# Another order of the six PSUM banks that a merge of attention groups uses, in a hybrid decoder step

## The chip, the cores and the metric

The kernel runs on one core of a Trainium2 chip. The metric is the time of one execution on the device in microseconds (us). The engines named below: PE is TensorE, DVE is VectorE, ACT is ScalarE, POOL is GpSimd, SP is the engine that issues most of the transfers. PEld is the loading of TensorE's stationary operand, which the trace lists apart from the matmuls.

## What is computed

One decoder layer for a prompt of 512 tokens and a sample batch of 8 tokens. An input projection feeds a state-space branch and an attention branch with three groups of heads (window and stride 128/1, 512/4, 2048/16); the three groups' outputs are combined with weights that come from their maxima and sums. Cut to the part around the change:

```python
outs, lses = [], []
for g, (win, dil) in enumerate(ATT_GROUPS):
    o, lse = _dilated_attn_prompt(qg, kg, vg, win, dil)      # prompt: 512 tokens
    # or: o, lse, kv_all = _dilated_attn_sample(qg, kg, vg, kv_bufs[g], win, dil)   # 8 samples, cached keys
    outs.append(o); lses.append(lse)
alpha = jax.nn.softmax(jnp.stack(lses, axis=-1), axis=-1)
o = jnp.einsum('bthdg,bthg->bthd', jnp.stack(outs, axis=-1).astype(F32), alpha)
o = o.reshape(b, t, D_ATT) * jax.nn.silu(z_att.astype(F32))
```

## The kernel before

The work of the core is one list of steps, `PLAN`, built by `plan()`. Every engine walks through the same list and does its own part of each step, in that order; semaphores join the engines. Weights come in items of 1 MB, are split by ACT (`wH`, the rounded part) and DVE (`wL`, the rest), and a projection step multiplies them with the activations as three products (high by high, high by low, low by high), in two halves of 260 columns, one PSUM bank each.

PSUM has eight banks. A `Bank` counts its uses: `take` (L329) makes PE wait until every earlier use of the bank was given back, and `free` on ACT (L1226) or DVE (L1550) gives it back after the reader has finished. PE waits in order, so whatever stands behind a `take` in the list waits as well.

The stretch of the change lies just behind the first barrier, which ends the prompt's attention. Its steps, in the order of the list:

1. `use` of the gate item `("za", 0)`: ACT takes a tanh of the two units' banks (0 and 1, then 2 and 6), DVE multiplies (L1619) and frees them. This is followed by `split` of the next item.
2. `proj` of unit 0 of `("za", 1)` on PE into banks 3 and 4, and its `use` (ACT tanh, DVE L1619, banks freed).
3. `turnq` (L800, L1794): PE turns the samples' queries in bank 5 (L806), DVE clears `qd` and copies them into it (L1795, L1799).
4. `merge` (L808, L1802): PE transposes the maxima `mst` and the sums `lst` of the three groups, four transposes of 128 columns for each of the six (group, kind) pairs (L815), each pair in a bank of its own out of `merge_banks` (L629): maxima in `merge_banks[g]`, sums in `merge_banks[NG + g]`. DVE copies them out (L1807) in the same order, maxima and sums of group 0, then of group 1, then of group 2, freeing each bank after its copy, and goes on to the merge weights (L1810 to L1826).
5. The key loop, `key` 0 to 24: `key` n turns block n of the cached keys from `ring` in bank 4 or 5 (four transposes, L833), ACT copies it to `KT`, and PE scores block n-1 against the samples' queries in bank 6 (L846: `KT` as the stationary operand of 128 by 128, two columns that move, eight instructions a block). Between one `key` and the next stands one piece of a projection, one of eight slices of the contraction: six matmuls of 260 columns (L666). The first eight pieces are unit 1 of `("za", 1)`, the next eight the `dt` item, the last eight unit 0 of `("bc", 0)`. `cm_bank` (L566) gives these the banks 2 and 3, then 0 and 1, then 2 and 3. Both banks of a unit are taken ahead of its first piece, that is, behind `key` 0 and before `key` 1.
6. ACT's exponentials for the merge (`mergeexps`, L1429) stand behind its copy of `key` 3.
7. `spread` (L823, L824: the merge weights spread over partitions), the sample's softmax (L854 to L872) and then the value loop, `value` 0 to 23 (L892: the stationary operand is 128 by 64, one column moves), with a `spread` between every few of them; then the second barrier and the state-space branch.

Of the kernel before, what the change touches and what calls it, by code (L numbers as in the profile page):

```python
# [366 lines left out]
def hybrid_kernel(nc, xT, wpack, params, consts, sel_in, state_conv, ssm_in, caches,  # L367
                  y_out, tail_out, ssmp_out, kvp_out, ssms_out, kvs_out):
    ctx = ExitStack()
    with ctx:  # L370
        def sem(name):
            return ctx.enter_context(nc.semaphore(name))

        def sb(name, shape, dt=F32):
# [153 lines left out]
        banks = [Bank(ctx.enter_context(nc.psum_tensor(f"bank{i}", [P, 512], F32)),  # L528
                      sem(f"filled{i}"), sem(f"freed{i}")) for i in range(8)]
# [96 lines left out]

            return banks[((7, 5) if i < 2 else (7, 6) if i < SPREAD_FIRST else (4, 6))[i % 2]]

        merge_banks = [banks[i] for i in (2, 6, 0, 3, 7, 1)]  # L629
        block = ctx.enter_context(nc.Block())  # L630


# [1519 lines left out]
```

How the kernel before makes its waits and increments, by code:

```python
    def take(self, pe, key):  # L329
        assert key not in self.uses, key
        if self.frees:
            pe.wait_ge(self.freed, self.frees)
        self.uses[key] = len(self.uses) + 1
        self.frees += 1
# [1 line left out]
    def full(self, eng, key):  # L337
        eng.wait_ge(self.filled, self.uses[key])
# [8 lines left out]
    def link(self, ins):  # L348
        self.n += 1
        ins.then_inc(self.sem, 1)
        self.eng.wait_ge(self.sem, self.n)
# [285 lines left out]
            def barrier():  # L637
                nbar[0] += 1
                if nbar[0] < 3:
                    pe.drain().then_inc(S["phase_ended"], 1)
                    pe.wait_ge(S["phase_ended"], 5 * nbar[0])
# [4 lines left out]
            def proj_cols(i, units, tile, kind, j):  # L646
                srcH, srcL = {"bs": (yH, yL), "ba": (oH, oL), "wo": (mH, mL)}.get(kind, (xH, xL))
                nk = SHAPES.get(kind, (KD,))[0]
                if kind == "ba":
                    pe.wait_ge(S["o_low_ready"], HP)
                for s in units:
                    bk = [cm_bank(i, s, hf) for hf in range(2)]
                    for hf in range(2):
                        if tile in (None, 0):
                            bk[hf].take(pe, ("cm", i, s, hf))
                    for k in range(nk) if tile is None else (tile,):
                        if kind == "bs" and j == 0:
                            pe.wait_ge(S["y_low_ready"], k + 1)
                            if k == 0:
                                pe.wait_ge(S["sample_y_low_ready"], 1)
```

## Time and profile before

| | |
|---|---|
| median of 3 runs | 1172.2 us (1166.47 to 1174.35) |
| profiled execution | 1172.2 us, of which 1170.4 us from its first to its last instruction (the span) |
| busy: PE / PEld / DVE / ACT / POOL | 1057.4 / 1002.3 / 693.0 / 525.9 / 238.1 us |
| mean granted TensorE clock | 0.943 of full speed |

Busy time is read against the span. Matmuls are pipelined and the ends of them are modelled, so PE's busy time is no measure of how near it is to its peak; in the timeline the distance from one start to the next is the price of an instruction, not its duration. The clock is granted at one of two levels, 1.2 or 2.4 GHz, shown as 0.50 and 1.00; a value between them is a mean over a stretch that holds both.

### The profile page before, as it was taken

To read this page: it belongs to the slowest core of one execution; us is meant where nothing else is said; L and a number is where in the kernel's file an instruction comes from. 1 tells how busy PE (TensorE), PEld (TensorE's weight loads), DVE (VectorE), ACT (ScalarE), POOL (GpSimd) and SP (SyncE) were. 2 spreads that over 40 slices of the span, in tenths; PEclk is the share of its full clock that TensorE was granted. 3 is DMA by queue.
4 is the path that set the end of the run, shared out by engine and by line. 5 is a ranking of instruction groups with operands and counts; after the bars stand their busy time and mean duration, and the time that the engine had idled before them with its cause. 6 is when DMAs were issued, how large, how long until landed. Compare 5 with 4: busy or idle time off the path is not lost.

```text
span 1170.4 us, 22371 instructions
## 1 busy us (share of the span) xinstructions
PE 1057.4 (90%) x8834; PEld 1002.3 (86%) x8834; DVE 693.0 (59%) x1082; ACT 525.9 (45%) x1266; POOL 238.1 (20%) x293
## 2 busy tenths in 40 slices
PE   3988888888989999886999999999998999599998
PEld 2988778888878889666999898998998999599998
DVE  6756465464747374346677776777764477824342
ACT  5434555464546544003545655556534666621210
POOL 0312122222222100000220221121210689500000
PEclk9998998998999999656999999999998999789999
DMA  8542235235341056254146254444556989332221
GB/s 352 217 172 109 115 147 198 73 149 213 124 166 50 25 204 239 66 177 165 75 157 264 111 218 167 164 173 160 221 227 257 358 304 368 121 146 97 85 100 46
DMA packets 30313, 198.31 MB, mean 169 GB/s; under 512 B 4537, under 2 KB 6809, under 8 KB 20705
## 3 DMA queue, kind: packets, MB, share of 16 engines
q1 hardware_dynamic: 25712, 183.35, 41.4%
q0 software_dynamic: 4496, 13.54, 3.0%
q8 instruction: 70, 1.15, 0.4%
q14 instruction: 35, 0.28, 0.1%
HBM read 180.16 MB, written 104.70 MB: 243 GB/s over the span
## 4 chain that ended last, share of the span: by engine, by line
PE 66%; DVE 14%; ACT 11%; issue 5%; DMA 2%; SPq 0%; POOL 0%; DVEq 0%; ACTq 0%; POOLq 0%
PE bank L666 36%; PE bank L700 7%; PE bank L715 6%; ACT wH L1224 3%; ACT Sx L1389 2%; DVE cacc L1628 2%; PE bank L892 2%; PE bank L846 2%; PE bank L966 1%; DVE yL L2033 1%; PE bank L984 1%; PE bank L958 1%; PE bank L1002 1%; DMA slot<-in_state_ssm 1%; DVE t L1734 1%
## 5 line engine op out<-in xcount | busy, mean ns | idle before, releaser
L666 PE MATMUL bank<-xH,wH 128*128 128x260 f32 x976 | 206.7, 293 | 10.0 <-DVEq L1551 7.0
L1607 DVE TENSOR_TENSOR wL<-w_raw,wH 128x2048 fp32r<-128x2048 f32 (+1 forms) x63 | 145.0, 2302 | 109.4 <-ACT wH L1224 107.4
L666 PE MATMUL bank<-xH,wL 128*128 128x260 f32 x976 | 197.9, 284 | 0.0
L666 PE MATMUL bank<-xL,wH 128*128 128x260 f32 x976 | 197.5, 284 | 0.0
L666 PEld LDWEIGHTS bank<-xH,wH 128*128 128x128 f32 x976 | 151.9, 191 | 17.8 <-issue 14.7
L700 PE MATMUL bank<-wH,xH 128*128 128x256 f32 x480 | 145.7, 304 | 23.1 <-DVEq L1551 10.1
L1224 ACT CAST wH<-w_raw 128x2048 fp32r<-128x2048 f32 (+1 forms) x63 | 119.1, 1891 | 96.5 <-PE bank L666 85.1
L666 PEld LDWEIGHTS bank<-xL,wH 128*128 128x128 f32 x976 | 152.0, 190 | 0.0
L666 PEld LDWEIGHTS bank<-xH,wL 128*128 128x128 f32 x976 | 151.8, 190 | 0.0
L700 PE MATMUL bank<-wL,xH 128*128 128x256 f32 x480 | 139.4, 290 | 0.0
L700 PE MATMUL bank<-wH,xL 128*128 128x256 f32 x480 | 139.3, 290 | 0.0
L700 PEld LDWEIGHTS bank<-wH,xH 128*128 128x128 f32 x480 | 95.1, 198 | 30.1 <-issue 25.6
L700 PEld LDWEIGHTS bank<-wH,xL 128*128 128x128 f32 x480 | 95.6, 199 | 0.0
L700 PEld LDWEIGHTS bank<-wL,xH 128*128 128x128 f32 x480 | 95.5, 199 | 0.0
L1165 POOL TENSOR_TENSOR t<-qn,ropeB 128x128 f32<-128x128 f32 (+1 forms) x120 | 60.7, 525 | 159.2 <-DVE qn L1730 158.6
L1628 DVE SCALAR_TENSOR_TENSOR cacc<-buf,wcv,cacc 128x544 f32<-128x544 f32 x72 | 56.5, 784 | 18.6 <-ACT cacc L1301 16.5
L715 PE MATMUL bank<-xH,wH 128*128 128x260 f32 x192 | 46.0, 313 | 15.4 <-DVEq L1551 11.2
L1389 ACT ACTIVATE Sx<-Sx,nm 128x128 f32<-128x128 f32 x96 | 37.3, 390 | 46.5 <-DVE nm L1765 31.7
L1192 POOL TENSOR_TENSOR Eb<-Eb,CT 128x512 f32<-128x512 f32 x32 | 54.0, 1708 | 11.6 <-ACT Eb L1468 11.6
L1477 ACT ACTIVATE Lb<-bank,nac 128x128 f32<-128x128 f32 x128 | 36.5, 368 | 44.0 <-PE bank L944 41.2
L666 PE MATMUL bank<-yH,wH 128*128 128x260 f32 x256 | 52.8, 288 | 3.4 <-DVE yL L2036 3.4
L666 PE MATMUL bank<-yL,wH 128*128 128x260 f32 x256 | 52.6, 287 | 0.0
(290 smaller groups left out, 2106.3 us busy)
## 6 DMA issues: line engine op xcount, KB each, us to landing
w_raw<-in_weights SPq DMA_DIRECT2D x62, 1024.0 KB, 5.1
out_kvs<-in_cache SPq DMA_DIRECT2D x16, 2044.0 KB, 11.0
ring<-in_cache SPq DMA_DIRECT2D x48, 256.0 KB, 3.1
slot<-in_state_ssm SPq DMA_DIRECT2D x16, 512.0 KB, 6.0
out_ssm_s<-slot POOLq DMA_DIRECT2D x16, 512.0 KB, 7.0
out_kvs<-in_cache SPq DMA_DIRECT2D x8, 508.0 KB, 6.5
out_kvp<-st POOLq DMA_DIRECT2D x18, 128.0 KB, 2.4
out_kvp<-vv POOLq DMA_DIRECT2D x18, 128.0 KB, 5.3
```

The source lines that it names most:

```text
L666: mm = pe.matmul(bk[hf].tile[:, 0:HALF], wslot(w, i)[:, k, s * P:(s + 1) * P], x[:, k, hf * HALF:(hf + 1) * HALF], start=(k == 0 and n == ...
L700: mm = pe.matmul(bk.tile[:, 0:HC], x[:, kk, row_columns(t)], wslot(w, i)[:, kk, :], start=(kk == 0 and n == 0), stop=(kk == KD - 1 and n = ...
L715: mm = pe.matmul(bk[hf].tile[:, 0:HALF], wslot(w, i)[:, k, unit * P:(unit + 1) * P], x[:, k, hf * HALF:(hf + 1) * HALF], start=(k == n == ...
L846: mm = pe.matmul(banks[6].tile[:, c:c + B + 1:B], KT[:, n % 2, hp, :], qd[:, q0, :], start=True, stop=True, skip_group_check=True)
L892: mm = pe.matmul(banks[7].tile[o:o + HD, hp * B + b:hp * B + b + 1], ring[:, m % RING, h * HD:(h + 1) * HD], pTs[:, g, h, b:b + 1], start= ...
L1165: ins = nc.gpsimd.tensor_tensor(o[:, :, y, :], v[:, :, 1 - y, :], rb, ALU.mult)
L1192: nc.gpsimd.tensor_tensor(Eb[:, u % 2, e, :], Eb[:, u % 2, e, :], CT[:, 0:T], ALU.mult).then_inc(S["scaled_c_ready"], 1)
L1224: return nc.scalar.copy(out, in_)
L1389: ins = A(Sx[:, n % 2, t, :], Sx[:, n % 2, t, :], ACT.Exp, bias=nm[:, n % 2, t:t + 1], accum_out=lst[:, g, t, h:h + 1])
L1477: ins = A(Lb[:, e, c, :], banks[5 + e].tile[:, c * P:(c + 1) * P], ACT.Exp, bias=nac[:, c, n:n + 1])
L1607: TT(wL[:, i % 2, 0:k * n], raw[:, i % 2, 0:k * n], wH[:, i % 2, 0:k * n].bitcast(F32), ALU.subtract)\
L1628: ins = STT(out=cacc[:, :], in0=bb[:, w:w + CONV], scalar=wcv[:, cu, w:w + 1], in1=cacc[:, :], op0=ALU.mult, op1=ALU.add)
```

## The change

One line: the order of the six banks in `merge_banks`.

```diff
-        merge_banks = [banks[i] for i in (2, 6, 0, 3, 7, 1)]
+        merge_banks = [banks[i] for i in (0, 6, 2, 1, 7, 3)]
```

Group 0's maxima and sums move from banks 2 and 3 to banks 0 and 1, group 2's from banks 0 and 1 to banks 2 and 3. Group 1 stays in 6 and 7. Nothing else is changed: the same instructions stand in the same order on every engine.

## Rows read from the trace of the kernel before

**Rows 1.** The page: the granted clock in 40 slices; the last chain by engine.
```profile
PEclk9998998998999999656999999999998999789999
PE 66%; DVE 14%; ACT 11%; issue 5%; DMA 2%; SPq 0%; POOL 0%; DVEq 0%; ACTq 0%; POOLq 0%
```

**Rows 2.** Timeline, 418 to 423 us: start, us, engine, what [idle before <-releaser].
```profile
418.77 0.60 PE L815 MATMUL bank<-con,mst 128*8 128x128 f32 x4
...
419.32 0.31 PEld L815 LDWEIGHTS bank<-con,lst 128*8 128x8 f32 x4 [0.25 <-DVEq L1551]
...
422.85 0.48 PE L666 MATMUL bank<-xH,wH 128*128 128x260 f32 x2 [0.74 <-DVEq L1551]
```

**Rows 3.** Timeline of DVE, 420 to 428 us: the merge's six copies.
```profile
421.14 0.68 DVE L1807 COPY mT<-bank 8x512 f32<-8x512 f32 x1 [0.24 <-DVE qd L1799]
...
421.97 0.68 DVE L1807 COPY lT<-bank 8x512 f32<-8x512 f32 x1
...
426.42 1.06 DVE L1807 COPY lT<-bank 8x512 f32<-8x512 f32 x1
```

**Rows 4.** Chain of waits, 425 to 472 us: start, us, what; one round, and the end.
```profile
425.04 0.82 PE bank L666 x6
425.86 0.44 PE bank L833 x4
426.30 0.79 PE bank L846 x8
...
471.81 0.42 PE bank L823
```

**Rows 5.** Stretches: us; busy PE, PEld, DVE, ACT, POOL; granted clock; DMA share, GB/s.
```profile
89.80:93.10 3.30, 2.06 (x10) 2.06 (x11) 2.23 (x6) 2.20 (x9) 1.05 (x2) 0.50 0.00 0
93.20:96.50 3.30, 3.30 (x18) 3.30 (x17) 1.25 (x3) 0.00 (x0) 1.06 (x2) 0.50 0.00 0
96.60:100.00 3.40, 3.29 (x29) 3.06 (x28) 1.04 (x3) 2.77 (x4) 0.00 (x0) 1.00 0.00 0
117.70:120.40 2.70, 0.00 (x0) 0.00 (x0) 1.24 (x5) 2.67 (x15) 0.00 (x0) 1.00 0.00 0
120.50:123.80 3.30, 2.94 (x13) 2.94 (x14) 2.21 (x4) 3.13 (x8) 1.06 (x2) 0.50 0.00 0
123.90:127.20 3.30, 2.83 (x24) 2.59 (x24) 2.66 (x4) 2.91 (x14) 1.26 (x3) 1.00 0.20 50
...
475.50:515.00 39.50, 36.38 (x457) 30.15 (x458) 12.52 (x24) 0.67 (x2) 0.00 (x0) 0.50 0.37 115
```

**Rows 6.** Busy time by stretch: the key loop (same columns).
```profile
423.00:471.00 48.00, 48.00 (x423) 48.00 (x423) 28.41 (x31) 19.35 (x30) 0.00 (x0) 1.00 0.65 226
```

**Rows 7.** Timeline of PE, 192 to 196 us, at clock 0.50.
```profile
192.25 0.64 PE L715 MATMUL bank<-xH,wH 128*128 128x260 f32 x2
192.68 0.64 PE L715 MATMUL bank<-xL,wH 128*128 128x260 f32 x2
...
194.85 0.63 PE L740 MATMUL bank<-con,st 128*128 128x128 f32 x2
195.27 0.75 PE L773 MATMUL bank<-con,Sx 128*128 128x128 f32 x4
```

**Rows 8.** Timeline of PE, 433 to 437 us, at clock 1.00.
```profile
435.47 0.41 PE L666 MATMUL bank<-xL,wH 128*128 128x260 f32 x2
435.71 0.40 PE L666 MATMUL bank<-xH,wL 128*128 128x260 f32 x2
```

**Rows 9.** Chain of waits, 488 to 549 us, at clock 0.50: narrow matmuls and spreads.
```profile
490.45 3.51 PE bank L892 x64
493.96 0.72 PE bank L823
494.68 0.43 PE bank L824
...
540.94 6.80 PE bank L908 x32
```

## The prediction

> **What bounds the kernel now.** I read the page first. The chain that ended last lies on PE for 66% of the span, with DMA at 2%, and the granted clock is near full almost everywhere except in a few slices in the middle [rows 1]. So the kernel goes with PE, and a change that costs PE time costs the kernel time, unless PE waits later for something that was not delayed. Then I read the timeline around the merge, since only its banks change. PE's transposes wait once, 0.25 us, for bank 3 to be freed by the gate's DVE work, and PE then waits 0.74 us more, behind the transposes of key block 0, until DVE's second merge copy has freed bank 3 for the projection [rows 2, 3]. Last I read the chain of waits through the key loop. It is PE without a gap: a projection piece of 0.82 us, four key transposes of 0.44, eight scoring matmuls of 0.79, in rounds of 2.05 us until the first spread at 471.81 [rows 4], all of it at full clock [rows 6].
>
> **The change part by part.** It adds and removes no instruction; it moves which bank is free when.
>
> Gain. Group 0's transposes now go to banks 0 and 1, which the gate's first unit has long freed, so the 0.25 us wait for bank 3 disappears from that place [rows 2]. Group 2's sums take bank 3 only four groups later and find it free. But nothing on DVE starts sooner: its first merge copy at 421.14 follows its own copies into `qd`, which follow the gate work [rows 3]. PE gets to key block 0 some 0.25 us sooner and has to wait at the next step anyway. I take the gain at nothing; the most it could be is 0.25 us.
>
> Loss, first term: the new wait. Behind key block 0 PE takes banks 2 and 3 for the first piece of the projection. Before, these were freed by the first two of DVE's six merge copies; now by the last two. The sixth copy starts at 426.42 and takes 1.06, so it ends at 427.48; before, PE's projection started 0.20 us after the end of the second copy (421.97 + 0.68 = 422.65, start 422.85) [rows 2, 3]. So it now starts at 427.69 instead of 422.85: **4.84 us** later. Queued behind that wait on PE are key block 1 and everything after it. No other PE work can cover it. ACT waits for PE's key blocks, and its exponentials for the merge stand behind its copy of block 3, so they come later too; DVE's merge weights follow them, but are not wanted before the first spread at the end of the loop.
>
> Loss, second term: the clock. PE is idle from about 421.9 to 427.7. In the trace an idle stretch of 2.70 us, from 117.70, was followed by clock 0.50 [rows 5]; the new one is more than 5 us long. So I expect the key loop to begin at half clock. The Trainium skill ("TensorE: Matmul & The Clock Gate", section on what is actually happening) says that the throttled state is the default and that activity releases it; the falls in this trace agree, and by its word "activity" alone the loop would soon be back at full clock, which is the first rival below.
>
> Does the clock come back inside the loop? In every return that I looked at, PE did wide matmuls back to back. After the fall near 120 us one such stretch brought it back (123.90 on). After the one near 90 us PE did ten matmuls and was busy for 2.06 of 3.30 us, and the clock was still at 0.50 in the next stretch; only after that one, which was solid projection, was it back at 96.60 [rows 5]. In the value loop PE was busy for 36.38 of 39.50 us, mostly with narrow matmuls of one moving column, with spreads of 512 columns in between (4.66 us for 64 narrow ones and a pair of spreads, of which 1.15 are wide), and the clock stayed at 0.50 throughout [rows 5, 9]. The key loop at half clock is a mix: wide work for 1.30 + 0.85 us and narrow for 1.70 us of each round (prices below). That is nearest to the stretch from 89.80, in length of wide work, and lies between it and the value loop. I take it that the clock doesn't come back until the loop ends. At full clock the same loop held it for 48 us [rows 6], but that says nothing on getting it back: the rows above speak against that. So one stall can throw the loop into a state that it doesn't leave.
>
> Prices at half clock. Wide projection matmuls: a pair of 260 columns takes 0.43 us from start to start (192.25 to 192.68), so six take 1.30; at full clock a pair takes 0.24, six 0.72, and the piece's 0.82 thus holds 0.10 of changeover, which I leave [rows 4, 7, 8]. A piece costs 0.58 more. Transposes of 128 columns: two in 0.42 us (194.85 to 195.27), four in 0.85 against 0.44: 0.41 more [rows 4, 7]. Scoring matmuls: the nearest row is L908, 32 in 6.80 us with 128-wide weights, 0.2125 each, eight in 1.70 against 0.79: 0.91 more [rows 4, 9]. Bounds for the last: nothing, if the narrow ones weren't slowed at all, and 0.91; I take 0.91, as the width of the weights is the same.
>
> From 422.85 to 471.81 there are 24 pieces, 23 key blocks turned and 24 scored: 24 x 0.58 = 13.9, 23 x 0.41 = 9.4, 24 x 0.91 = 21.8, together **45.1 us**. The first two spreads go at half clock too: the first costs 0.72 + 0.43 instead of about 0.77 until DVE starts on it, **0.4 us** [rows 4, 9]. From 475.50 on the clock was at 0.50 already, so nothing is added there. What would hide part of it: none on PE; transfers are paced by the key blocks and have more time now.
>
> Sum: 4.84 + 45.1 + 0.4 = 50.3 us. The profiled execution took 1172.2 us, which is also the median of the three runs shown, so 1172.2 + 50.3 = **1222.5 us**.
>
> **The rivals.**
>
> *The clock falls but comes back at once.* Activity of any kind in the loop would do, the narrow matmuls included. It would be back after 3.3 to 6.7 us, the lengths of the low stretches near 120 and near 90 us [rows 5]. At half clock a round costs 2.05 + 0.58 + 0.41 + 0.91 = 3.95 us, so 1.90 of every 3.95 us are lost: 1.6 to 3.2 us. Time: 1172.2 + 4.84 + 2.4 = about 1179.5. For it: the loop's PE is busy without a gap. Against it: so is the value loop's.
>
> *Only the wait.* The clock doesn't fall: 1172.2 + 4.84 = 1177.0. Against it: it fell on 2.70 us of idleness [rows 5].
>
> *Part of the loop at half clock.* The mix brings the clock back somewhere on the way, anywhere between 1180 and 1212 us.
>
> *Not slower.* The mechanism: with banks 0 and 1 free early, DVE would begin its copies early enough to have all six done when PE has turned key block 0. It pays if they end by 422.65, that is, start about 4.8 us before 421.14, at 416.3. The gain would be the waits of 0.25 and 0.74 us, time 1171.2. Against it: DVE's first copy is held by DVE's own queue (0.24 us idle before it, `qd` ahead of it), not by a bank [rows 3], and PE's first transposes for it start at 418.77 [rows 2].
>
> **How the numbers follow.** My forecast 0.78; the clock back at once 0.12; only the wait 0.04; part of the loop 0.04; not slower 0.02. The forecast's own range: if the narrow matmuls didn't slow at all it would be 1222.5 - 21.8 = 1200.7; if every changeover of 0.10 us in 71 groups doubled, 1222.5 + 7.1 = 1229.6; the runs shown lie within -5.7 and +2.2 us of their median. So 1198 to 1232, which takes in a little of the part-way case: about 8 in 10. A measurement of this kernel can tell about 1%, 11.7 us, from no change. Slower by over that: 0.78 + 0.04 = 0.82. Within it: the quick return, only the wait, and not slower, 0.18, of which I give 0.01 to faster.
>
> **What would show it.** The first projection piece behind the merge would start near 427.7, with PE idle over 5 us before it, released by DVE's free. The clock from there to the end of the value loop would read 0.50. A round of the key loop would last near 3.95 us, its scoring part 1.70, and the first spread would start near 522 instead of 471.8. From the second barrier on the two traces would run alike, some 50 us apart. It would be wrong if the clock in that stretch reads 1.00 after the first few us, or if L846 costs 0.79 at half clock as well.

## The result and the profile after

The changed kernel takes 1214.81 us (median of three, 1212.89 to 1220.96) against 1172.2: ratio 1.0395, 95% interval 1.0326 to 1.0464, slower. Its profiled execution took 1216.03 us, with a span (first to last instruction) of 1214.2 against 1170.4 and a mean granted clock of 0.907 against 0.943.

On the page, the granted clock in 40 slices shows where it went (it answers to [rows 1]): six slices at five or six tenths where there were three.

```profile
span 1214.2 us, 22371 instructions
PEclk9998998998999955555699999999999899889999
PE 65%; DVE 14%; ACT 10%; issue 5%; POOL 2%; DMA 2%; SPq 0%; DVEq 0%; ACTq 0%; POOLq 0%
```

The timeline around the merge (it answers to [rows 2, 3]; the columns are start, us, engine, what, and the idle time before):

```profile
419.23 0.68 DVE L1807 COPY mT<-bank 8x512 f32<-8x512 f32 x1 [0.24 <-DVE qd L1799]
...
419.48 0.60 PE L833 MATMUL bank<-con,ring 128*128 128x128 f32 x4
...
424.45 1.04 DVE L1807 COPY lT<-bank 8x512 f32<-8x512 f32 x1
...
425.69 0.77 PE L666 MATMUL bank<-xH,wH 128*128 128x260 f32 x2 [5.61 <-DVEq L1551]
426.26 0.64 PE L666 MATMUL bank<-xL,wH 128*128 128x260 f32 x2
426.69 0.64 PE L666 MATMUL bank<-xH,wL 128*128 128x260 f32 x2
```

Every merge copy runs as before, but the first projection piece now waits for the sixth instead of the second: 5.61 us of idleness in front of it where there were 0.74. This execution reached the merge 1.91 us sooner than the one of before (first copy at 419.23 against 421.14), which has nothing to do with the change: until then the clock had been low for 30.7 us in its trace and for 34.1 in the one of before. Measured from that copy, the piece starts 6.46 us later, where it was 1.71 later: 4.75 us more.

The chain of waits from there (it answers to [rows 4]: start, us, what):

```profile
425.69 1.64 PE bank L666 x6
427.33 0.85 PE bank L833 x4
428.18 1.50 PE bank L846 x8
429.68 1.51 PE bank L666 x6
431.19 0.85 PE bank L833 x4
432.04 1.50 PE bank L846 x8
...
516.11 1.50 PE bank L846 x8
517.61 0.72 PE bank L823
```

A round takes 3.86 us where it took 2.05, and it is the same instructions. The loop from the first piece to the first spread takes 91.9 us against 49.0. The stretches tell why (they answer to [rows 5, 6]; the third number from the end is the granted clock):

```profile
420.00:425.60 5.60, 0.08 (x1) 0.00 (x0) 4.85 (x5) 0.58 (x1) 0.00 (x0) 0.71 0.15 47
425.70:470.00 44.30, 44.30 (x206) 44.30 (x207) 22.19 (x26) 10.67 (x17) 0.00 (x0) 0.50 0.44 162
470.00:517.50 47.50, 47.50 (x224) 47.50 (x222) 2.29 (x1) 8.92 (x13) 0.00 (x0) 0.50 0.25 76
517.60:572.50 54.90, 44.17 (x509) 36.33 (x509) 23.06 (x44) 3.43 (x6) 0.00 (x0) 0.50 0.35 115
573.00:579.00 6.00, 3.78 (x32) 3.57 (x30) 5.83 (x6) 0.00 (x0) 0.00 (x0) 1.00 0.76 317
```

The clock fell inside the idle stretch and read 0.50 for the whole key loop and the whole value loop, 150 us, until the dense projection behind the second barrier. (In the value loop it read 0.50 before the change too [rows 5], so what is lost lies in the key loop.) PE was busy for every one of the 91.8 us of the two key loop stretches; the busy shares alone show nothing of the loss.

### The profile page after: what moved, and what is told of

Read it like the earlier page. It is cut to its first block, busy times and chain, and to the rows that moved or that the text cites. A ratio compares the mean times of both kernels' runs of the same rounds, so it can differ in the third digit from the quotient of the medians.

```text
span 1214.2 us, 22371 instructions
## 1 busy us (share of the span) xinstructions
PE 1099.2 (91%) x8834; PEld 1044.2 (86%) x8834; DVE 692.5 (57%) x1082; ACT 525.9 (43%) x1266; POOL 236.0 (19%) x293
## 4 chain that ended last, share of the span: by engine, by line
PE 65%; DVE 14%; ACT 10%; issue 5%; POOL 2%; DMA 2%; SPq 0%; DVEq 0%; ACTq 0%; POOLq 0%
PE bank L666 34%; PE bank L700 6%; PE bank L715 6%; PE bank L846 3%; ACT wH L1224 3%; ACT Sx L1389 2%; DVE cacc L1628 2%; PE bank L892 2%; PE bank L833 2%; PE bank L966 1%; DVE yL L2033 1%; PE bank L984 1%; PE bank L958 1%; DMA out_ssm_s<-slot 1%; POOL outer L1204 1%
## 5 line engine op out<-in xcount | busy, mean ns | idle before, releaser
L666 PE MATMUL bank<-xH,wH 128*128 128x260 f32 x976 | 213.6, 301 | 15.6 <-DVEq L1551 12.6
L666 PE MATMUL bank<-xH,wL 128*128 128x260 f32 x976 | 203.3, 291 | 0.0
L666 PE MATMUL bank<-xL,wH 128*128 128x260 f32 x976 | 203.0, 291 | 0.0
L666 PEld LDWEIGHTS bank<-xH,wH 128*128 128x128 f32 x976 | 157.5, 197 | 23.4 <-issue 20.6
L666 PEld LDWEIGHTS bank<-xL,wH 128*128 128x128 f32 x976 | 157.6, 197 | 0.0
L666 PEld LDWEIGHTS bank<-xH,wL 128*128 128x128 f32 x976 | 157.4, 197 | 0.0
L715 PE MATMUL bank<-xH,wH 128*128 128x260 f32 x192 | 46.0, 313 | 15.4 <-DVEq L1551 11.1
```

The lines of the kernel that those rows point to most:

```text
L666: mm = pe.matmul(bk[hf].tile[:, 0:HALF], wslot(w, i)[:, k, s * P:(s + 1) * P], x[:, k, hf * HALF:(hf + 1) * HALF], start=(k == 0 and n == ...
L715: mm = pe.matmul(bk[hf].tile[:, 0:HALF], wslot(w, i)[:, k, unit * P:(unit + 1) * P], x[:, k, hf * HALF:(hf + 1) * HALF], start=(k == n == ...
```

## The experiments

The theory: the change costs a wait of about 4.8 us, the idleness in it drops the clock, and the key loop, once at half clock, can't get it back, because each round has a narrow part (the eight scoring matmuls, with two moving columns each). The rivals: that the place of the banks or the late start slows the loop; and that a clock once lost stays lost until the phase ends, whatever runs. Each kernel was timed in turn with the kernel before on the same chip; the ratios are against those runs. Lines that an edit adds shift the line numbers a little in some rows.

**1. Wide work in the wait.** The changed kernel, with

```diff
+            def filler(b, count):                      # bank b, results thrown away
+                bk = banks[b]
+                pe.wait_ge(bk.freed, bk.frees)
+                bk.frees += 1
+                for n in range(count):
+                    mm = pe.matmul(bk.tile[:, 0:HALF], xH[:, 0, 0:P], xH[:, 0, 0:HALF], start=True, stop=True)
+                mm.then_inc(bk.freed, 1)
...
+                    if it == ("za", 1) and a[1:] == ((1,), 0):
+                        filler(5, 44)
                     proj_cols(i, a[1], a[2] if len(a) > 2 else None, *it)
```

> The changed kernel, with 44 extra matmuls of 260 columns (results thrown away, in bank 5) on TensorE inside the new wait, ahead of the take of banks 2 and 3. At full clock they last about 44 x 0.117 = 5.1 us and fit into the 5.6 us of idleness. Theory (the wait costs 4.8 us, the idleness costs the clock, and a loop at half clock can't get it back): the wait still ends with the sixth copy, but the clock stays at 1.00, so the key loop takes about 49 us as before, and the time is 1172.2 + 4.8 + up to 0.5 = about 1177. Rival (the loop is slow because of where the banks lie or because of the late start itself): near 1215.

Measured: 1176.44 us, ratio 1.0085 (1.0055 to 1.0114). The timeline and the stretch of the key loop:

```profile
422.02 5.47 PE L648 MATMUL bank<-xH 128*128 128x260 f32 x44
427.97 0.36 PE L674 MATMUL bank<-xH,wH 128*128 128x260 f32 x1 [0.48 <-DVEq L1561]
```

```profile
428.00:477.00 49.00, 49.00 (x429) 48.98 (x430) 24.36 (x27) 19.19 (x30) 0.00 (x0) 1.00 0.64 220
```

The wait is still there, the piece starts when it would have, and the clock holds, at 1.00 in the wait (418.8 to 428.0) and behind it: the loop ran from 427.97 to its first spread at 476.85, 48.9 us, as before (49.0). From the first merge transpose (419.04) to the piece took 8.93 us against 4.08 (418.77 to 422.85), so the wait by itself costs 4.85 us. So 44 useless matmuls made the changed kernel some 36 us faster (1.0395 - 1.0085 = 3.1%). The ratio stands for 10 us, more than these 4.85. The two profiled executions, which reached the merge at nearly the same time, differ by 4.2 us in span (1174.6 and 1170.4), as the wait has it. The medians behind the ratio come from times that spread over 7 us (this kernel) and 8 us (the one before); that the rest is this spread is likely, but not shown.

**2. Wide work after the wait.**

```diff
+                    if it == ("za", 1) and a[1:] == ((1,), 3):
+                        filler(7, 32)
```

> The changed kernel, with 32 extra matmuls of 260 columns (bank 7, thrown away) in one piece ahead of the fourth projection piece of the key loop: pure extra work, after the wait. Theory: three rounds at half clock as in the changed kernel, then the burst of wide work brings the clock back during it, and the rest of the loop (about 21 rounds) runs at 2.05 us instead of 3.86: 1172.2 + 4.8 + 3 x 1.8 + burst of 4 to 7 = about 1188, so more work and less time. Rival (the loop can't hold or regain the clock after the wait for another reason): 1215 + 5 = 1220.

Measured: 1179.99 us, ratio 1.0116 (1.0095 to 1.0137). The stretches: three rounds, the burst, the rest of the loop.

```profile
422.20:433.70 11.50, 11.50 (x54) 11.50 (x55) 3.17 (x5) 2.32 (x5) 0.00 (x0) 0.50 0.49 182
433.80:440.00 6.20, 6.20 (x32) 6.20 (x33) 6.03 (x6) 1.01 (x2) 0.00 (x0) 0.55 0.14 42
440.20:482.80 42.60, 42.60 (x376) 42.60 (x374) 15.08 (x17) 15.88 (x24) 0.00 (x0) 1.00 0.59 195
```

The wait is not filled here, the clock is lost, and three rounds go at half clock. The burst brings it back, and then the same loop that couldn't regain it holds it for the 42.6 us that are left. The loop has two states, and it stays in the one in which it is put. I had forecast 1188, and 1180 came out. The forecast started from 1172.2, while the kernel before took 1165.97 on this chip: 14 us more than that was measured, where the terms made 16. In the profiled execution the loop with the burst took 60.75 us, 11.8 more than the 48.96 of before, as the terms had it; but it reached the merge at 413.3 us, 5.4 us sooner than the kernel before in its trace, with the clock low for 17.1 us ahead of it instead of 34.1. That is scatter ahead of the edit.

**3. The wait without the banks.** The kernel before, its bank order kept, with

```diff
+                    if it == ("za", 1) and a[1:] == ((1,), 0):
+                        pe.wait_ge(banks[1].freed, banks[1].frees)     # DVE's sixth merge copy
```

> The kernel before, its bank order untouched, with one wait added: TensorE's first projection piece behind key block 0 waits until the vector engine has freed the bank of its sixth merge copy. Theory: the same idleness and the same clock as in the changed kernel, 1213 to 1219. Rival (which banks are used matters by itself): 1177, the wait alone.

Measured: 1215.15 us, ratio 1.0417 (1.0384 to 1.0449). It is the changed kernel again: PE idles for 5.45 us, and the loop takes 91.8 us at clock 0.50. The place of the banks has no part in it.

```profile
416.30:421.60 5.30, 0.00 (x0) 0.00 (x0) 4.60 (x5) 0.51 (x1) 0.00 (x0) 0.69 0.16 49
421.70:513.40 91.70, 91.70 (x428) 91.70 (x428) 24.47 (x27) 19.64 (x30) 0.00 (x0) 0.50 0.35 118
```

**4 and 5. A shorter wait.** The same with `banks[7]` (the fourth copy) and with `banks[6]` (the third).

> As the last, but waiting for the fourth merge copy: the piece starts at about 425.3 us instead of 422.85, with TensorE idle for about 3.4 us in front of it. Theory, by the fall after 2.70 us of idleness in the trace of before: the clock falls here too, and the loop stays at half clock: 1172.2 + 2.4 + 43 - 2 = about 1215. If the clock holds instead: 1174.6.

> As the two waits before, on the kernel before, but for the third merge copy: the first projection piece starts 1.2 us later than before, with TensorE idle for about 2 us in front of it. If an idleness of this length drops the clock, the loop latches at half clock and the time is about 40 us longer; if it doesn't, 1.2 us longer. The trace of before has a fall with 1.61 us of idleness at 315 us and none with 1.26 us at 412 us, so theory gives this one an even chance; it is there to find where the change would stop to hurt.

Measured: 1214.2 us, ratio 1.041 (1.0383 to 1.0438) for the fourth, and 1212.42 us, ratio 1.0362 (1.0314 to 1.041) for the third. The timeline in front of the piece, and the loop behind it, first for the fourth copy:

```profile
424.60 0.77 PE L666 MATMUL bank<-xH,wH 128*128 128x260 f32 x2 [3.07 <-DVEq L1553]
```

```profile
424.60:516.40 91.80, 91.80 (x428) 91.80 (x428) 26.66 (x29) 19.63 (x30) 0.00 (x0) 0.50 0.35 118
```

and for the third:

```profile
424.16 0.52 PE L666 MATMUL bank<-xH,wH 128*128 128x260 f32 x2 [1.88 <-DVEq L1553]
424.48 0.64 PE L666 MATMUL bank<-xL,wH 128*128 128x260 f32 x2
```

```profile
422.30:424.10 1.80, 0.00 (x0) 0.00 (x0) 1.56 (x2) 0.59 (x1) 0.00 (x0) 1.00 0.10 31
424.50:515.70 91.20, 91.20 (x428) 91.20 (x426) 27.36 (x30) 19.64 (x30) 0.00 (x0) 0.50 0.36 120
```

The waits last 5.6 (5.45 in experiment 3), 3.07 and 1.88 us, and the kernels take the same time within their intervals. In the third the clock read 1.00 through the wait and fell as the loop began. With 0.74 us it held [rows 2, 6]. So the loss isn't in proportion to the wait: 1.1 us more of it than the kernel before has costs 42 us (ratio 1.0362), and what the next 3.7 us add is too little for these intervals to tell. Nor is it the luck of single executions: all 15 timed executions of the changed kernel and of experiments 3 to 5 took 1207.64 us or more, and all 51 of the kernel before 1176.32 or less.

**6 and 7. The loop without its narrow part.** In both kernels the scoring of key blocks 2 to 22 is left out, and its signal is given by the first key transpose:

```diff
+                            if hp == 0 and 3 <= n < B * NG:
+                                mm.then_inc(S["keys_scored"], 1)
...
+                        if 2 <= n < B * NG - 1:
+                            continue
                         for hp in range(HP):
```

> The changed kernel without the narrow scoring matmuls of key blocks 2 to 22 (21 of 24 blocks: the samples' attention is not computed rightly, its work on the other engines stays). Theory (the loop can't regain the clock because of the narrow part of each round): a round at half clock is 1.51 + 0.85 us, all wide, so the clock comes back after 3.4 to 6.8 us, and this kernel is only about 4.8 + 3 = 8 us slower than the kernel before with the same cut. Rival (once lost, the clock stays lost until the phase ends, whatever runs): 4.8 + 24 x 1.1 = 31 us slower than that kernel.

> The kernel before with the same cut of 21 scoring groups (0.79 us each at full clock): about 16 us less than before, unless the loads of the cached keys become the bound of the shorter loop. It is the yardstick for the kernel of the same cut with the changed bank order.

Measured: 1167.0 us for the changed order, ratio 0.999 (0.9966 to 1.0014), and 1157.29 us for the order of before, ratio 0.9895 (0.9853 to 0.9937). The two differ by 9.7 us, where theory gave 8 and the rival 31. In the traces the wait makes 4.8 of them, and the loop, 44.7 us against 39.7, another 4.9. The stretches of the changed order:

```profile
422.70:433.60 10.90, 10.90 (x51) 10.90 (x52) 3.13 (x5) 1.76 (x3) 0.00 (x0) 0.50 0.51 192
433.70:453.90 20.20, 16.11 (x133) 15.23 (x131) 18.70 (x21) 13.35 (x20) 0.00 (x0) 1.00 0.74 260
454.00:460.80 6.80, 5.35 (x25) 5.36 (x26) 2.32 (x2) 1.17 (x2) 0.00 (x0) 0.50 0.83 284
460.90:467.20 6.30, 6.30 (x54) 6.13 (x53) 0.00 (x0) 2.94 (x5) 0.00 (x0) 1.00 0.64 181
```

The first two scored blocks are still in it, and the clock comes back at 433.6, 3.1 us behind the last of their scoring (430.50) and 10.9 us behind the start of the loop. It is lost once more near 454, on a wait for cached keys, and comes back again at 460.8, in the same loop. The order of before loses it on the same wait (446.7) and has it back at 450.1. So a clock once lost doesn't stay lost until the phase ends. In the short loop the loads become a bound, which clouds the times of both kernels: the order of before came out 12 us below the whole kernel and not 16. The wait in the changed order, 3.4 us in the other:

```profile
PE bank L833 <- DMA ring<-in_cache: 3.7, 1, 3.7
```

**8. A quarter of the narrow part.** The changed kernel, `for hp in range(1)` in place of `range(HP)` in the scoring: three quarters of the scores are left out.

> The changed kernel with two of the eight scoring matmuls per key block (a quarter of the scores; the rest of them is not computed). A round at half clock is 1.51 + 0.85 + 0.38 = 2.74 us, at full clock 1.46. If the smaller narrow part lets the clock return: 1172.2 - 24 x 0.59 + 4.8 + 3 = about 1166. If the loop still stays at half clock: 1172.2 + 4.8 + 24 x 2.74 - 48.9 = about 1194. Theory leans to the return.

Measured: 1160.62 us, ratio 0.9922 (0.9894 to 0.995). The clock returned, and soon: one stretch of the loop at half clock, and 1.00 from 425.1 on. The time is 5 us under the 1166 forecast for a return; 3 of them are that the kernel before took 1169.09 us on this chip and not 1172.2.

```profile
421.90:425.00 3.10, 3.10 (x14) 3.10 (x15) 3.03 (x5) 0.59 (x1) 0.00 (x0) 0.50 0.00 0
425.10:460.60 35.50, 31.83 (x271) 31.15 (x270) 21.22 (x23) 18.71 (x29) 0.00 (x0) 1.00 0.83 291
```

Same wait, same fall, and the loop leaves the low state by itself once two scoring matmuls stand in a round and not eight. That it is the narrow part that keeps it there is shown by this and the pair above. Which side of that part does it, the narrow matmuls or the loading of their operands, which was cut with them, is not told apart.

**9 and 10. The same means elsewhere.** In the kernel before the clock is at 0.50 from 475.5 to 526.7 us, and again from 533.5, in the wait ahead of the dt rows, to 553.8. Extra wide matmuls stand in two waits there, and in the second kernel also ten in the midst of L908:

```diff
                     pe.drain().then_inc(S["phase_ended"], 1)
+                    if nbar[0] == 2:
+                        filler(5, 22)
...
                 elif op == "dtrows":
+                    filler(7, 70)
                     pe.wait_ge(S["decay_rows_ready"], 1)
...
                     for u in range(UNITS):
+                        if u == UNITS // 2:            # the second kernel alone
+                            filler(7, 10)
```

> The kernel before (its own bank order) with extra matmuls of 260 columns, thrown away, in two waits of TensorE behind the value loop: 22 in the wait behind the second barrier (518 to 523 us, clock 0.50 there) and 70 in the wait of 8.8 us ahead of the dt rows (530.7 to 539.5). If wide work in a wait keeps or regains the clock at no cost, then the projection behind the barrier (15 matmuls at half clock, 3.3 us) costs about 1.7 us less, and the dt stretch (12 small transposes 1.5 us, 32 narrow matmuls 6.8 us, and 5.6 us of projection at half clock) costs 3.4 to 6.7 us less: 5 to 8 us faster than before in all, about 0.995. Rival: the narrow matmuls of that stretch drop the clock again at once, and the projection behind them is slow as before: 2 to 4 us faster.

> As the last, with ten more extra matmuls (about 1.2 us at full clock) in the middle of the 32 narrow ones, to carry the clock through them. If the narrow stretch is what drops it, this one is 1 to 3 us faster than the last; if it isn't, 1.2 us slower.

Measured: 1163.64 us, ratio 0.9969 (0.9946 to 0.9991), and 1167.62 us, ratio 0.9988 (0.9968 to 1.0009). The first has the lowest median of all these kernels that compute everything, some 3 us under the kernel before, as the rival said; by its interval it may be 1 to 6 us. Its stretches:

```profile
530.00:540.00 10.00, 8.10 (x69) 7.89 (x67) 9.38 (x21) 3.11 (x9) 0.00 (x0) 1.00 1.00 395
540.00:550.00 10.00, 9.89 (x53) 9.66 (x54) 4.26 (x8) 2.95 (x9) 0.00 (x0) 0.55 0.02 8
```

The first filler served: from 523 to 530 us, the projection behind the barrier, the clock read 0.94 where the kernel before began at 0.50, and that projection took 5.9 us where it took 7.4. The second held the clock up to 540, but it ended 2.0 us ahead of the narrow stretch, and the clock fell within a microsecond of its start: L908 still took 6.8 us (540.88 to 547.70). In the second kernel it fell at the same place, before the ten matmuls came, and they went at half clock; its median is 4 us above the first's, where 1 to 3 us less or 1.2 us more was forecast, but the intervals overlap. So filler in a wait paid where wide work stood right behind it; whether filler up to the last moment would have carried the clock into the narrow stretch wasn't tried.

## Why the prediction came out as it did

The forecast was 1222.5 us in a range of 1198 to 1232; 1214.81 was measured. Its mechanism is what the runs show: a longer wait, a clock lost in it, and a loop that doesn't get it back. Not every term had its size.

- *The wait.* Forecast 4.84 us, measured 4.75 in the changed kernel and 4.85 in experiment 1. The strided copies took 1.04 instead of 1.06.
- *The clock falls.* It did, and experiment 1 shows that this, far more than the wait, is the cost. The row for it was weaker than it read. The stretch of 2.70 us from 117.70 is a part of a wait of 3.16 us, and the same trace holds one of 2.68 us, until 343.79, behind which the clock stayed at 1.00. The new wait of 5.61 us was long enough all the same. Experiment 5 shows that 1.88 us in this place are enough; the prediction had not seen how near the kernel before stands to the edge.
- *It doesn't come back in the loop.* It stayed at 0.50 for the loop and the phase behind it, and experiments 6 and 8 show that the narrow part is what keeps it there. The price that the prediction gave the rival of a quick return, a few us, is what the loop costs with a quarter of the narrow matmuls. The Trainium skill ("TensorE: Matmul & The Clock Gate", on what is actually happening) has it that activity releases the throttle. Experiments 2, 6 and 8 agree for wide work; the loop at 0.50, with PE busy without a gap, does not bear it out for busy time as such.
- *The prices at half clock.* The step that missed is the price of the scoring matmuls. I took L908's 0.2125 us, eight in 1.70; they took 1.50, that is 0.71 more than at full clock and not 0.91. Over 24 groups that is 4.8 us too much. Six projection matmuls took 1.51, not 1.40: the changeover that I had left at 0.10 came to 0.21 (1.51 - 1.30). That is 2.6 us too little. The two errors partly cancel, which is luck. The four transposes took the 0.85 forecast. In all the loop cost 43.0 us more, not 45.1.
- *The spreads.* From the first spread to DVE's first product it took 1.26 us instead of 0.77, 0.5 more against 0.4 forecast.
- *The sum.* 4.75 + 43.0 + 0.5 = 48.2 us in this stretch, and indeed PE's first transposes for the dt rows start at 585.75 instead of 539.46, which is 46.3 later, or 48.2 with the 1.91 us by which this execution was early. The spans differ by 43.8 us: 1.9 are that early arrival, and 2.5 were won back later. After 600 us the clock was low for 24 us in all where it was 27 before. That shows in the last low stretch, where 62 projection matmuls took 9.16 us and 61 had taken 10.22, and is worth some 1.3 of the 2.5; the rest stays open. So of the 7.7 us by which the forecast was too high, 2.1 are its terms (50.3 against 48.2), 4.4 the early arrival and what was won back, and 1.2 the difference between the profiled execution and the median.

## What to carry to other kernels

A wait on TensorE has two prices: its length, and what the clock does after it. Before a bank or a buffer is given to a reader that frees it later, look at what stands behind its next `take`: if that is a loop that mixes wide matmuls with many narrow ones, a microsecond more of idleness can put the whole loop at half clock, as it did here, and busy shares won't show it; the granted clock by stretch and the length of a round do. In this kernel three things put it right: an order of banks without the wait (the kernel before), wide work in the wait, even useless, and fewer narrow matmuls in a round.

## What was not expected of the hardware

The narrowest row was the surprise: 0.74 us of idleness in front of this loop did nothing, 1.88 us cost 42 us, and 5.6 us cost no more than the intervals can tell. The length of a wait alone doesn't decide, though. In the kernel before PE waited 2.68 us and went on at full clock; in experiment 4, at the same point of the program, which its edit doesn't touch, it waited 2.65 us and the clock fell 1.5 us later:

```profile
343.79 0.35 PE L700 MATMUL bank<-wH,xH 128*128 128x256 f32 x1 [2.68 <-DVEq L1551]
344.00:350.00 6.00, 6.00 (x52) 6.00 (x52) 4.20 (x9) 2.87 (x12) 2.66 (x6) 1.00 0.01 3
...
340.35 0.36 PE L702 MATMUL bank<-wH,xH 128*128 128x256 f32 x1 [2.65 <-DVEq L1553]
342.00:345.00 3.00, 3.00 (x16) 3.00 (x15) 1.09 (x2) 0.39 (x1) 1.05 (x2) 0.50 0.00 0
```

In experiment 8 a wait of 2.87 us for cached keys in the midst of the loop passed at 1.00 as well. In front of the key loop, though, every timed execution with 1.88 us or more of plain idleness lost its 40 us.

The clock, once low, followed neither PE's busy time (busy without a gap for 91.8 us at 0.50) nor the weight loads, which were busy for the same 91.7 us. And the same instructions held the full clock for 42.6 us in experiment 2 that could not raise it in the changed kernel. And the stretch ahead of the merge, which no edit touches, ended between 412.8 us (experiment 3, clock low for 17.1 us until then) and 419.0 us (experiment 1, low for 34.1 us): the clock is a source of scatter in this kernel even where nothing is changed.
